# A hybrid decoder layer on eight cores: normalisations, key and retention transposes and the next group's rows at other blocks, and three weight pairs on half the rows

**Trace summary.** How to read it: one execution, slowest core, us unless ns; L and a number is a source line. 1 busy time by engine, 2 the same in 40 slices (tenths; PEclk the granted TensorE clock), 3 DMA queues, 4 the chain that set the end, 5 groups by cost and what they waited for, 6 DMA issues and landing times.

```text
span 13040.2 us, 160363 instructions; the slowest of 8 cores (12461.9 to 13040.2 us)
## 1 busy us (share of the span) xinstructions
PE 12489.0 (96%) x64712; PEld 6242.9 (48%) x64712; DVE 2730.9 (21%) x4475; ACT 2084.8 (16%) x3457; POOL 174.5 (1%) x280
## 2 busy tenths in 40 slices
PE   6889999999999999999989999999999999999999
PEld 3344444444444444445534554455446445544554
DVE  1021220221202212122201321141114012311321
ACT  1021120210202202111211221021112111210210
POOL 0000000000000000000000000000000000000000
PEclk9999999999999999999999999999999999999988
DMA  9965444444444444446995435434543454344333
GB/s 208 218 186 164 149 159 150 158 164 148 161 149 163 160 151 160 161 153 176 237 275 191 142 139 188 153 133 149 190 150 130 158 182 150 131 165 174 136 126 122
DMA packets 324623, 2138.27 MB, mean 164 GB/s; under 512 B 34736, under 2 KB 36016, under 8 KB 91440
## 3 DMA queue, kind: packets, MB, share of 16 engines
q1 hardware_dynamic: 254592, 1807.86, 39.6%
q0 software_dynamic: 60224, 285.23, 10.2%
q10 hardware_dynamic: 9072, 34.82, 0.9%
HBM read 2102.60 MB, written 197.13 MB: 176 GB/s over the span
## 4 chain that ended last, share of the span: by engine, by line
PE 86%; DMA 7%; DVE 4%; issue 2%; ACT 1%; DVEq 0%; ACTq 0%; POOLq 0%; POOL 0%; SPq 0%
PE PS L295 85%; DMA WS<-wu 3%; DMA WS<-wd 2%; PE PS L430 1%; DMA sd<-WS 1%; DVE XNT L433 0%; ACT XNTOK L417 0%; DVE Xs L447 0%; DVE REG L643 0%; DVE REG L645 0%; DVE REG L641 0%; DMA REG<-sgu_w 0%; DVE REG L433 0%; DMA XST<-x 0%; DVE RST L713 0%
## 5 line engine op out<-in xcount | busy, mean ns | idle before, releaser
L295 PE MATMUL PS<-XNT,WS 128*128 128x512 bf16 (+1 forms) x22016 | 4770.8, 380 | 164.6 <-DVE XNT L433 92.5
L295 PE MATMUL PS<-WS,REG 128*128 128x512 bf16 (+1 forms) x18560 | 3752.4, 365 | 71.8 <-DMA WS<-wd 69.8
L295 PEld LDWEIGHTS PS<-XNT,WS 128*128 128x128 bf16 x22016 | 2191.6, 100 | 2689.9 <-issue 441.1
L295 PE MATMUL PS<-REG,WS 128*128 128x512 bf16 x14080 | 3063.5, 381 | 19.2 <-DVE REG L433 13.5
L295 PEld LDWEIGHTS PS<-WS,REG 128*128 128x128 bf16 x18560 | 1828.3, 99 | 1977.7 <-issue 195.8
L295 PEld LDWEIGHTS PS<-REG,WS 128*128 128x128 bf16 x14080 | 1381.2, 98 | 1696.0 <-issue 51.9
L508 DVE TENSOR_TENSOR REG<-PS,REG 128x512 bf16<-128x512 f32 (+1 forms) x992 | 672.1, 679 | 5926.1 <-PE PS L295 5909.9
L506 ACT ACTIVATE REG<-PS 128x512 f32<-128x512 f32 (+1 forms) x992 | 579.9, 586 | 5882.4 <-PE PS L295 5871.6
L479 DVE TENSOR_TENSOR REG<-PS,GS 128x512 f32<-128x512 f32 x448 | 308.5, 690 | 2904.4 <-PE PS L295 2902.1
L482 ACT ACTIVATE REG<-PS 128x512 f32<-128x512 f32 x448 | 266.6, 596 | 3108.7 <-PE PS L295 1939.2
L295 PE MATMUL PS<-WS,XNT 128*128 128x256 bf16 x5632 | 630.6, 273 | 15.0 <-DMA WS<-win 11.7
(11 more groups left out here) (97 smaller groups left out, 2285.6 us busy)
## 6 DMA issues: line engine op xcount, KB each, us to landing
WS<-sg SPq DMA_DIRECT2D x440, 1024.0 KB, 5.0
WS<-su SPq DMA_DIRECT2D x440, 1024.0 KB, 5.4
WS<-sd SPq DMA_DIRECT2D x400, 1024.0 KB, 5.0
WS<-sin_ SPq DMA_DIRECT2D x200, 1024.0 KB, 5.9
Xs<-x POOLq DMA_DIRECT2D x64, 1024.0 KB, 11.1
WS<-wg POOLq DMA_DIRECT2D x44, 1024.0 KB, 32.0
WS<-wu POOLq DMA_DIRECT2D x44, 1024.0 KB, 35.6
sg<-WS SPq DMA_DIRECT2D x44, 1024.0 KB, 10.9
```

Of the source, the lines that this page charges most:

```text
L295: A("pe", lambda e, o=out, l=lhsT, r=rhs, st=start, sp=stop: e.matmul(o, lhsT=l, rhs=r, start=st, stop=sp), reads=reads, writes=[("ps", ps)])
```

**Timings so far.**

| what | value |
|---|---|
| time, median of 3 runs | 12964.89 us (12958.31 to 12965.4) |
| the profiled execution's own time | 13041.89 us |
| its span, core 1 (the slowest) | 13040.2 us |
| spans of the even cores 0, 2, 4, 6 | 12461.9 to 12476.9 us |
| spans of the other odd cores 3, 5, 7 | 12946.9 to 12960.8 us |
| PE busy, core 1 | 12489.0 us, 96% of the span |
| DVE, ACT, POOL busy, core 1 | 21%, 16%, 1% |
| chain that ended last, by engine | PE 86%, DMA 7%, DVE 4%, issue 2%, ACT 1% |

**Reference program.**

```
h = swiglu(rmsnorm(x), wg1, wu1, wd1);  x = x + 0.5 * rmsnorm(h)       # feed-forward, width 5632
z = rmsnorm(x) @ w_in;  q, k, v, g, u, vs = split(z)                    # each 1024 wide
ret = layernorm(retention_chunkwise(rotary(q), rotary(k), v)) * silu(g) # 8 heads of 128, chunks of 128
sgu = gelu(u) * (tril(W_s) @ layernorm(gelu(vs)) + b_s)                 # 8 groups, chunks of 128
x = x + rmsnorm(concat(ret, sgu) @ w_out)
h = swiglu(rmsnorm(x), wg2, wu2, wd2);  x = x + 0.5 * rmsnorm(h)
```

**Modification.** Five places. (1) Feed-forward 2 begins with three weight pairs on half the rows instead of two, and its `S3(2)` and `S3(3)` stand before units 2 and 5 of the first half. (2) `S3(3)` of the next group's rows moves from behind the last matmul of feed-forward 2 to before chunk 2 of the last column block. (3) In `mix`, `ret_d` of two heads moves behind the next `k_block` (the last ones behind u blocks), `k_flush(i)` behind the q block, `sgu_mm(6)`, `sgu_mm(7)` ahead of the last `ret_d`. (4) In the output projection `S2(tt)` stands one step behind `S1(tt)`, `S3(0)` before the last but one step and `S3(1)` behind it. (5) In a prefix group `S2` of the next group's rows moves ahead of the k blocks and `S3(i)` comes one block earlier.

```diff
@@ ffn
-                for b in range(2):
+                for b in range(3):
...
-                    for j in range(4):
+                    for j in range(6):
...
-                b0 = 2
+                b0 = 3
...
                     for tt in range(nt):
+                        if ("mid", tt) in dhooks:
+                            dhooks[("mid", tt)]()
                         for fb in range(2, 6):
@@ mix
                 k_block(i, nt)
+                if i > 1:
+                    ret_d(2 * i - 4, nt)
+                    ret_d(2 * i - 3, nt)
                 if i > 0:
                     ret_ab(2 * i - 2, nt)
                     ret_ab(2 * i - 1, nt)
                 v_block(i, nt)
+                proj_fm(i, nt, lambda b, cc, i=i: rotary(b, 2 * i + cc, nt, QT, kQT(2 * i + cc)))
                 k_flush(i, nt)
-                proj_fm(i, nt, lambda b, cc, i=i: rotary(b, 2 * i + cc, nt, QT, kQT(2 * i + cc)))
...
                 g_block(i, nt)
-                if i > 0:
-                    ret_d(2 * i - 2, nt)
-                    ret_d(2 * i - 1, nt)
...
             u_block(0, nt)
+            ret_d(4, nt)
+            ret_d(5, nt)
             ret_ab(6, nt)
...
             u_block(2, nt)
+            sgu_mm(6, nt)
+            sgu_mm(7, nt)
             ret_d(6, nt)
             ret_d(7, nt)
-            sgu_mm(6, nt)
-            sgu_mm(7, nt)
...
+            after = {}
             for tt in range(nt):
-                for cb in (2, 3):
-                    if tt == nt - 1 and cb == 3:
-                        mid.s3(0)
...
-                mid.s1(tt)
-                if tt >= 1:
-                    mid.s2(tt - 1)
-            mid.s2(nt - 1)
+                k = 2 * tt + 1
+                after.setdefault(k, []).append(lambda tt=tt: mid.s1(tt))
+                after.setdefault(min(k + 1, 2 * nt - 1), []).append(lambda tt=tt: mid.s2(tt))
+            for k in range(2 * nt):
+                tt, cb = k // 2, 2 + k % 2
+                if k == 2 * nt - 2:
+                    mid.s3(0)
...
+                h_evac(b, tt, cb)
+                if k == 2 * nt - 2 and nt > 2:
+                    mid.s3(1)
+                for fn in after.get(k, []):
+                    fn()
@@ prefix groups
                 for i in range(4):
+                    if i == 0:
+                        S2(0)
+                        if nn > 1:
+                            S2(1)
+                    elif i + 1 < nn:
+                        S2(i + 1)
                     k_block(i, nt)
-                    if i < nn:
-                        S2(i)
                     if i > 0:
                         k_flush(i - 1, nt)
-                    if 0 < i <= nn:
-                        S3(i - 1, "f1pre", (XNTB, kXNTB))
-                for t in range(3, nn):
-                    S3(t, "f1pre", (XNTB, kXNTB))
+                    if i < nn:
+                        S3(i, "f1pre", (XNTB, kXNTB))
                 k_flush(3, nt)
@@ main groups
-                halves = [(0, 2, {0: lambda m=mid2: m.s3(1), 2: lambda m=mid2: m.s3(2)}),
-                          (2, nt, {0: lambda m=mid2, nt=nt: m.s3(nt - 1)})]
+                halves = [(0, 2, {2: lambda m=mid2: m.s3(2), 5: lambda m=mid2, nt=nt: m.s3(nt - 1)}), (2, nt, {})]
...
                 if nn == 4:
-                    dh[("post", 3)] = lambda: S3(3, "f1pre")
+                    dh[("mid", nt - 2)] = lambda: S3(3, "f1pre")
```

More of the change, by code:

```diff
@@ L860, in mix @@
             sl = [w_get(("out", 4 + q)) for q in range(4)]
+            after = {}
             for tt in range(nt):
-                for cb in (2, 3):
-                    if tt == nt - 1 and cb == 3:
-                        mid.s3(0)
[L865 to L870, removed]
-                mid.s1(tt)
-                if tt >= 1:
-                    mid.s2(tt - 1)
-            mid.s2(nt - 1)
+                k = 2 * tt + 1
[5 more added lines that the diff above has]
+                    mid.s3(0)
+                b = ps_next()
+                for q in range(2):
+                    out_mm(sl[(cb - 2) * 2 + q], tt, b, q * 256)
+                    if tt == nt - 1:
+                        w_free(1)
+                h_evac(b, tt, cb)
[3 more added lines that the diff above has]
+                    fn()
         for tt in range(n0):
@@ L908, in program @@
                     load_x(nch + tt, tt)
+                done = 0
                 for i in range(4):
+                    if i == 0:
[4 more added lines that the diff above has]
+                        S2(i + 1)
                     k_block(i, nt)
-                    if i < nn:
-                        S2(i)
                     if i > 0:
                         k_flush(i - 1, nt)
-                    if 0 < i <= nn:
-                        S3(i - 1, "f1pre", (XNTB, kXNTB))
-                for t in range(3, nn):
-                    S3(t, "f1pre", (XNTB, kXNTB))
+                    if i < nn:
+                        S3(i, "f1pre", (XNTB, kXNTB))
                 k_flush(3, nt)
@@ L951, in fin, with post3 @@
                 dma("pool", Y[o:o + 128, :], H[:, tt, :], "st%d" % tt, reads=kH(tt))
[L952 to L956, removed]
+            def post3(nxt=nxt):
                 if nxt is not None:
```

**Estimate beforehand.** PE, 96% busy, was taken as the bound, so gains come only from its gaps and the slow matmuls behind them. 132 + 5 + 43 + 0 - 30 = 150 us off 12964.89 gave 12815 us, range 12690 to 12895.

**Outcome.** The kernel now needs 1.4% less time.

The changed kernel took 12776.32, 12778.01 and, in the profiled execution, 12786.1 us: a ratio of 0.9859 (95% interval 0.9837 to 0.9881) to the kernel before, or 183 us of 12964.89 less. The forecast was 12815, the range 12690 to 12895. Executions in which the cores of a die show a lower granted clock are left out throughout, and as the only trace of the kernel with places 1 and 4 alone is of one (18760.34 us, clock 0.649 on core 1), no waits are read for it. In the kernel after, all lines from `rotary` on are two higher (L647 is now L649, L658 L660, L724 L726, L733 L735).

The account below looks back on a forecast made before the run.

Parts of the forecast that it names:

- Part 1: Mixing stage: with key transposes behind the q block, PE's waits shrink to about 0.6 us; gain 8.4 us per main group.
- Part 2: Mixing stage: `ret_d` behind the next k block is covered by 13.8 us of PE; gain 18 us per main group.
- slack of 2 to 3 us: Mixing loop: DVE has 27 us of work where PE needs some 31, so it fits with this to spare.
- rival B: Mixing loop: DVE's slack is used up, `ret_d` or a bank waits 4 us at three places; 12887 us; chance 0.10.
- The first main group: Cold weights, DMA full in feed-forward 2: mixing's saving partly goes to transfers, third pair idles DMA 7 us; +5 us taken.
- Part 3: End of feed-forward 2: the wait for the next group's `S3(3)` goes at five boundaries; gain 43 us.
- Part 4: Output projection: waits for XNT shrink but a new wait of about 5 us comes; 12.5 against 13.1, taken as 0.
- the ring: Output projection: each chunk's loop through `S1`, ACT and DVE takes about 10.5 us where PE needs 7.1.
- Part 5: Prefix groups: both reciprocals before the first rotary start feed-forward 1 2.4 us later, 8.6 in the first group; -30 us.
- Rival A: Output projection and prefix groups: everything pays, the rings don't bind as ACT and DVE run further ahead; 12643 us; chance 0.13.
- Rival C: Main groups: with fewer gaps the granted clock falls to 0.87 instead of 1.00; slower, 13595 us; chance 0.03.
- rival D: No change: besides rival B, tiles behind held pairs land late (-36 us) and rings are at their worst; 12973 us; chance 0.04.

**Why the prediction was right, and where its sizes were off.**

The sum was right in sign and size, 150 us forecast and 176 to 183 measured, and no part came out with the other sign. Of the 26 us by which core 3's gain of 176.3 exceeds the 149.8 of the table, 12.7 are in the four warm groups, 10.6 in the two rows of the first main group and 2.3 in the prefix groups. By its steps:

- **Part 1**, key transposes: 8.4 forecast, 9.1 in the rows; the remaining wait of 0.6 is 0.51.
- **Part 2**, `ret_d`: 18 forecast, 19.6 in the rows, together with the `sgu_mm`. The slack of 2 to 3 us of VectorE held: no transposes wait at i = 1 to 3, and rival B is out. The last `ret_d` still waits 1.65, as costed.
- **The first main group** was the step that failed in its mechanism: "what the mixing stage saves is partly given to transfers". It is not: 26.0 of the change and 28.0 of the mixing moves alone came through in the first mixing stage, and the cold stretch behind it gave 29.9 for the second. The idle DMA of the third pair, "about two more half units (7 us)", is there and was sized too small, about 10. The two rows of the table hold 50.6 where 40.0 was forecast; less the 28.4 and 6.7 that the mixing moves and `S3(3)` gave alone in a warm group, that leaves about 15 where +5 was taken. The total came out near all the same, as 10 us are little beside the 132 and 43 of parts 1 to 3.
- **Part 3**, `S3(3)`: 8.6 a boundary forecast. The wait is gone, and the pitch fell by 6.7 to 9.4 on the four odd cores where this was the only edit. It is no wait that differs: from 6900 us on PE's waits come to 140.6 us on core 3 and to as much on core 5, so the matmuls themselves took longer on core 3; why was not followed further.
- **Part 4**: the ring of 10.5 us is 9.96, the new wait of about 5 is 4.22, XNT(1) is still awaited, 3.21, and the first Silu costs 1.83 where 1 was taken. What the pitch of the change has beyond parts 1 to 3 in a warm group is 3.1 on core 3 (38.2 less 28.4 less 6.7), but 0.9, -0.8 and -0.7 on cores 1, 5 and 7: not to be told from the forecast's 0. The zero is a balance: the third pair (about 1 for it) and the ring (about 5 against it) are what the runs show inside.
- **Part 5**: -30 forecast, -27.9 in the table, -34 in the run on its own. A group loses 2.9 on core 3 and 1.9 to 2.4 on the other odd cores, where 2.4 was forecast; in the first group 7.0 stand against 8.6, and the 1.9 of the table is that 7.0 less a start that happened to be 4.7 us earlier and 0.4 in the matmuls behind. The mechanism, the second reciprocal ahead of the rotary, holds: moving it back regains 2.1 of the 2.9. What the forecast did not see is how much stood beside it: the list behind the reciprocal is the bound, and taking work out of it gains 11.0.

Rival A asked that the rings don't bind; the new wait of 4.22 us, and the 5.6 us a group that opening the ring of part 4 gave, say that they do. Rival C asked for a lower granted clock with fewer gaps; core 3 went from 0.975 to 0.983. In rival D the held pairs are 34 us (5.7 six times), not 36; nothing hangs on it. The Trainium skill ("TensorE: Matmul & The Clock Gate", section "Seeing it yourself") states that a die falls to 13/16 of full clock once three of its cores run dense matmuls; all eight cores do so here at 0.983 to 0.989, so its rule does not show in these rows.

**What to carry to other kernels.**

When an engine waits, sum up the list of the engine that it waits for over the whole stretch: where that list is as long as the stretch, moving the waiter changes only the name of the wait (3.32, 2.51 and 1.88 us became 8.68), and only work taken out of the stretch gains. Before moving a norm earlier, look at the one-element instructions in it: a reciprocal of 0.16 us held up 33 us of work for 4.2 us because it stood in front of it in an in-order list, and moving it back was worth 2.1 us a group. And look at a part that is forecast at nothing with both its halves apart: here the ring (about 5 us a group) could be dropped and the rest kept.

**What was not expected.**

The stretch with full DMA took back nothing of the 28 us that PE saved just ahead of it, and yet lost about 10 us to one more pair of weights held. And single traces of the same code differ by more than some of the parts: the first prefix group ended at 810.63 and 816.39 us, and the cold group took 1245.14 and 1259.03 us on the same core. So a part worth a few us is read better from the pitch of warm groups, over all cores that run it, than from the span.
